# A decoder step on eight cores: summing the squares of x on VectorE, with one product with the ones on TensorE

## The chip, the cores and the metric

The kernel runs on the 8 cores of one Trainium2 chip, as one program whose cores share nothing but memory bandwidth: each takes one eighth of a prompt (128 of 1024 positions, with all positions before them for the keys) and one of eight decoding samples. The metric is the device time of the slowest core, in microseconds (us), as the median of several runs.

## The reference

One layer of a decoder with two parallel head groups, a state-space group and a latent attention group. What matters here is its beginning, a norm of x over its 1024 columns and one projection:

```python
def rmsnorm(x, g):
    xf = x.astype(jnp.float32)
    r = lax.rsqrt(jnp.mean(xf * xf, axis=-1, keepdims=True) + EPS)
    return (xf * r * g.astype(jnp.float32)).astype(x.dtype)

def project(x, g, w):
    return jnp.split(rmsnorm(x, g) @ w, IN_SPLITS, axis=-1)
```

The rest (convolution, scan, attention over the prompt and over a paged cache, output projection, a gated feed-forward network) follows in later blocks, which the change does not touch.

## The kernel before

Three blocks follow each other, each ended by a barrier of all engines: `project_block` (norm, input projection, convolution), `keys_block` (keys, values, scan, the cached pages) and `finish_block` (attention, output projection, feed-forward). The order within an engine is the order in which its instructions are written; semaphores set it between engines.

The change is in the stage of `project_block` that loads x. x comes transposed, in KD = 8 chunks of 128 partitions (128 of the 1024 model columns) by TOKS = 1042 positions, into four buffers `x_raw` (chunk k into buffer k % 4; in the trace `e_raw`). Of each chunk are made:

- `x_hi` (ScalarE, L310): x times the gain, rounded to the float format in which TensorE multiplies fast;
- `x_lo` (VectorE, L397): what the rounding left;
- `sq` (two buffers, in the trace also `e_raw`): its square divided by 1024. Chunks with odd k are squared by ScalarE (L309), those with even k by VectorE (L394).

TensorE adds the squares over the partitions and over the chunks: for each chunk it multiplies the 128 x 128 ones with `sq`, in three pieces of 348, 348 and 346 columns into three PSUM banks, and accumulates over k (L482; `c["ones"]` is part of `g_con` in the trace). This product is in full float32, and each of its matmuls is recorded as two. A square's buffer is free again when `sq_used` says so. Then ScalarE takes the logarithm of the three pieces (L315) and the exponential (L319), and VectorE refines the result (L167 to L169) to `rbc`, the reciprocal root for each position.

SyncE issues the loads: the gain, chunk 0, the constants (with the ones), chunks 1 to 3, and chunk k from 4 on as soon as `x_lo` of chunk k - 4 is done (L250). Behind each of chunks 4 to 7 it issues a block of weights (L244), and then the small tensors. ScalarE and VectorE split the first four blocks of weights as they split x, behind chunks 4 to 7: `high` (L301) and `low` (L386).

TensorE's queue holds the 24 matmuls of L482, and then the projections (`products`, L475): for each of the nine tiles of positions first the latent, rotary and step-size columns, then six tiles of the convolution's columns, then the query latents and gates. Each product is made of three matmuls (hi times hi, hi times lo, lo times hi). The first ones need `x_hi`, `x_lo` and the weights, not the norm; `rbc` is needed at L500, behind the third tile, where 18 matmuls of one column turn it into a column. POOL clears a strip of `e_raw` (L273) when the squares have been used.

Of the kernel before, what the change touches and what calls it, by code (L numbers as in the profile page):

```python
# [18 lines left out]
ALU = mybir.AluOpType  # L19
ACT = mybir.ActivationFunctionType  # L20
# [4 lines left out]
D = 1024  # L25
KD = D // P
# [153 lines left out]
def project_block(nc, a, g, ps):  # L180
# [6 lines left out]
    S = Sems(nc, "p_")  # L187
    c = g.c
# [13 lines left out]
    XR = 4  # L202
    x_raw, sq = [g.raw[:, i, 1:RAWW] for i in range(XR)], [g.raw[:, XR + i, 1:RAWW] for i in range(2)]

    acc, th = [nc.alloc_sbuf_tensor_at(f"p_{n}", [P, TOKS], F32, offset=g.wup_at + 4 * KV * WUP * i) for i, n in enumerate(("acc", "th"))]
# [3 lines left out]
    pieces = [(5 + i, slice(i * third, min((i + 1) * third, TOKS))) for i in range(3)]  # L209
# [27 lines left out]
    with nc.Block() as block:  # L237
# [28 lines left out]
        @block.gpsimd  # L266
        def _(pool):
            pool.memset(g.ckv[:, 0, :], 0.0)
            pool.memset(g.lss[:, :], 1.0)
            pool.memset(rstd[:, 0:1], 1.0).then_inc(S["cleared"], 1)  # L270
            pool.wait_ge(S["x_lo_done"], KD)
            pool.wait_ge(S["sq_used"], KD)
            pool.memset(g.raw[:, :, 0:HALO], 0.0).then_inc(S["halo_cleared"], 1)  # L273

            chain = Chain(S["pool_chain"])
            pool.wait_ge(S["kv_taken"], NT)
            pool.wait_ge(S["smalls"], 16 * len(g.smalls))
            x1, x2 = g.ckv[:, :, KL:KL + HALF], g.ckv[:, :, KL + HALF:KL + ROPE]
            co, si = g.rope[:, :, 0:HALF], g.rope[:, :, HALF:ROPE]
            for dst, by1, by2, op in ((g.kr[:, :, 0:HALF], co, si, ALU.subtract), (g.kr[:, :, HALF:ROPE], si, co, ALU.add)):  # L280
                pool.tensor_tensor(out=krp[0], in0=x1, in1=by1, op=ALU.mult)
                chain(pool, pool.tensor_tensor(out=krp[1], in0=x2, in1=by2, op=ALU.mult))
                chain(pool, pool.tensor_tensor(out=dst, in0=krp[0], in1=krp[1], op=op))
            pool.tensor_tensor(out=krq, in0=g.kr[:, :, :], in1=g.kr[:, :, :], op=ALU.mult).then_inc(S["krq_done"], 1)

        @block.scalar
        def _(act):
# [15 lines left out]
            act.wait_ge(S["gain"], 16)  # L303
            for k in range(KD):
                act.wait_ge(S[f"x{k % XR}"], 16 * (k // XR + 1))
                if k % 2 == 1:
                    if k >= 2:
                        act.wait_ge(S["sq_used"], k - 1)
                    act.activation(sq[k % 2], x_raw[k % XR], ACT.Square, scale=D ** -0.5).then_inc(S["sq_odd"], 1)  # L309
                act.activation(x_hi[:, k, :], x_raw[k % XR], ACT.Copy, scale=attn_g[:, k:k + 1]).then_inc(S["x_hi_done"], 1)  # L310
                if k >= KD - 4:
                    high(k - KD + 4)
            act.wait_ge(S["sq_used"], KD)
            for bank, cols in pieces:
                act.activation(rbc[:, cols], ps[:, bank, 0:cols.stop - cols.start], ACT.Ln, bias=c["eps"]).then_inc(S["ss_ln"], 1)  # L315

# [28 lines left out]
            for j, count in enumerate(UNITS_AHEAD):  # L345
                for _ in range(count):
                    high(next(ahead))
                cols = conv_cols[j]
# [29 lines left out]
        def _(dve):  # L378
# [9 lines left out]
            dve.wait_ge(S["gain"], 16)  # L388
            for k in range(KD):
                dve.wait_ge(S[f"x{k % XR}"], 16 * (k // XR + 1))  # L390
                if k % 2 == 0:
                    if k >= 2:
                        dve.wait_ge(S["sq_used"], k - 1)
                    dve.scalar_tensor_tensor(out=sq[k % 2], in0=x_raw[k % XR], scalar=1.0 / D, in1=x_raw[k % XR], op0=ALU.mult,  # L394
                                             op1=ALU.mult).then_inc(S["sq_even"], 1)
                dve.wait_ge(S["x_hi_done"], k + 1)
                dve.scalar_tensor_tensor(out=x_lo[:, k, :], in0=x_raw[k % XR], scalar=attn_g[:, k:k + 1], in1=x_hi[:, k, :].bitcast(F32),  # L397
                                         op0=ALU.mult, op1=ALU.subtract).then_inc(S["x_lo_done"], 1)
                if k >= KD - 4:
                    low(k - KD + 4)  # L400
# [9 lines left out]
            for j, count in enumerate(UNITS_AHEAD):  # L410
# [7 lines left out]
                if j < CT - 1:  # L418
                    for i, (_, cols) in enumerate(pieces):
                        lo, to = max(cols.start, T0), HALO + META - T0  # L420
                        ins = dve.tensor_tensor(out=g.raw[:, j, lo + to:cols.stop + to], in0=ps[:, bank_of(j, i), lo - cols.start:cols.stop - cols.start],
                                                in1=rbc[:, lo:cols.stop], op=ALU.mult)
                else:
                    n = OWN + 4
                    ins = dve.tensor_tensor(out=g.raw[:, j, RAWW - n:RAWW], in0=ps[:, bank_of(j, 1), 0:n],
                                            in1=rbc[:, TOKS - n:TOKS], op=ALU.mult)
                ins.then_inc(S["xbc_taken"], 1)

                cols = conv_cols[j]
# [3 lines left out]
                for s in range(1, 4):  # L433
                    dve.wait_ge(S[f"tap{s - 1}"], j + 1)
                    dve.scalar_tensor_tensor(out=acc[:, 0:n], in0=g.raw[:, j, cols.start - 3 + s:cols.stop - 3 + s], scalar=g.cw[:, j, s:s + 1],
                                             in1=acc[:, 0:n], op0=ALU.mult, op1=ALU.add).then_inc(S[f"tap{s}"], 1)
# [4 lines left out]
                                         op1=ALU.mult).then_inc(S["conv_silu"], 1)  # L441
# [26 lines left out]
        @block.tensor  # L468
        def _(pe):
            def products(dst, w, k, cols, wcols, first, last, turned=False):  # L470

                slot = w % SLOTS
                for m, (x, u) in enumerate(((x_hi, w_hi), (x_hi, w_lo), (x_lo, w_hi))):
                    xs, ws = x[:, k, cols], u[slot][:, wcols]
                    ins = pe.matmul(dst, *((ws, xs) if turned else (xs, ws)), start=first and m == 0, stop=last and m == 2)  # L475
                return ins

            pe.wait_ge(S["consts"], 16)
            for k in range(KD):
                pe.wait_ge(S["sq_odd" if k % 2 else "sq_even"], k // 2 + 1)  # L480
                for bank, cols in pieces:
                    ins = pe.matmul(ps[:, bank, 0:cols.stop - cols.start], c["ones"], sq[k % 2][:, cols], start=(k == 0), stop=(k == KD - 1))  # L482
                ins.then_inc(S["sq_used"], 1)
            for t in range(NT):
                R = rows(t)
                if t >= 4:
                    pe.wait_ge(S["kv_taken"], t - 3)
                for m in range(4):
                    if t == 0:
                        pe.wait_ge(S["lo_done"], at_unit["kv", m] + 1)  # L490
                        pe.wait_ge(S["x_lo_done"], 2 * m + 2)
                    for i in range(2):
                        k = 2 * m + i
                        ins = products(ps[0:R, kv_bank(t), 0:NKV], at_unit["kv", m], k, cols_of(t), slice(i * NKV, (i + 1) * NKV), k == 0, k == KD - 1)
                ins.then_inc(S["kv_ready"], 1)
                if t == 2:

                    pe.wait_ge(S["rbc_done"], len(pieces))
                    for u in range(NT):
                        ins = pe.matmul(ps[0:rows(u), 2, u:u + 1], rbc[0:1, cols_of(u)], c["ones"][0:1, 0:1], start=True, stop=True)  # L500
                    ins.then_inc(S["rcol_ready"], 1)
            for j in range(CT):
                n = at_unit["xbc", j]
                pe.wait_ge(S["lo_done"], n + 1)
                if j == 1:
                    pe.wait_ge(S["kv_taken"], NT)
                    pe.wait_ge(S["rstd_done"], 1)
                if j >= 2:
                    pe.wait_ge(S["xbc_taken"], j - 1)
                parts = [cols for _, cols in pieces] if j < CT - 1 else [slice(0, T0), slice(TOKS - OWN - 4, TOKS)]  # L510
                for i, cols in enumerate(parts):
                    bank = bank_of(j, i)
                    for k in range(KD):
                        ins = products(ps[:, bank, 0:cols.stop - cols.start], n, k, cols, slice(k * P, (k + 1) * P), k == 0, k == KD - 1, turned=True)
                ins.then_inc(S["xbc_ready"], 1)
            for kind, name, count in (("q", "q_ready", QL), ("z", "z_ready", SW)):
                for m in range(4):
                    n = at_unit[kind, m]
                    pe.wait_ge(S["lo_done"], n + 1)
                    for t, zb, qb in z_tiles:  # L520
                        if kind == "q" and m == 0 and t == 0:
                            pe.wait_ge(S["xbc_taken"], CT - 1)
                        for i in range(2):
                            k = 2 * m + i
                            ins = products(ps[0:rows(t), zb if kind == "z" else qb, 0:count], n, k, cols_of(t), slice(i * count, (i + 1) * count),
                                           k == 0, k == KD - 1)
                    ins.then_inc(S[kind + "_used"] if m < 3 else S[name], 1)
# [1543 lines left out]
```

## Time and profile before

| what | us |
|---|---|
| median of 3 runs | 560.33 |
| lowest, highest | 559.27, 560.42 |
| span of the profiled execution, slowest core (core 3) | 557.7 |
| spans of the eight cores | 550.3 to 557.7 |
| PE (matmul) busy | 516.2 (93%) |
| DVE busy | 309.3 (55%) |
| ACT busy | 247.1 (44%) |
| POOL busy | 17.3 (3%) |

The span runs from the first to the last instruction of a core. The profiled execution has no time of its own beside its span; the span is 2.6 us under the median of the runs, which also count what lies before and after it. Busy shares are averages over the whole span; what counts for the change is the first 35 us, where the load of x, ScalarE, VectorE and PE follow each other.

### The profile page before, as it was taken

What the parts mean: (1) busy time and instruction counts of PE and PEld (TensorE: products, weight loads), DVE (VectorE), ACT (ScalarE), POOL (GpSimd) and SP (SyncE); (2) the same over time, 40 slices, a digit from 0 to 9 for tenths busy, and PEclk for the clock granted to TensorE, in tenths of its full rate; (3) what the DMA queues carried; (4) which work ended last, traced back from release to release, by engine and by line L of the source; (5) the groups of instructions that cost most, each with busy time, mean ns of one, the idle gap of its engine ahead of it and who ended that gap; (6) DMA issues with size and microseconds to landing.
All of it is one profiled execution on the core that took longest, in us unless ns stands there. A gap on an engine that the chain in (4) does not pass through costs nothing. (4 is left out here: it accounts for less than half of the span.)

```text
span 557.7 us, 7506 instructions; the slowest of 8 cores (550.3 to 557.7 us)
## 1 busy us (share of the span) xinstructions
PE 516.2 (93%) x2872; PEld 385.9 (69%) x2872; DVE 309.3 (55%) x568; ACT 247.1 (44%) x456; POOL 17.3 (3%) x38
## 2 busy tenths in 40 slices
PE   3799999999799996999998959999989999999996
PEld 2489999998446875888885636884356666666663
DVE  2860037676727363565756363443568667767733
ACT  3734323244537463534441213333277566566631
POOL 0000300000060100000000000000000000000000
PEclk9998999997979997999997986999989999999999
DMA  7851001135299300000000008992004667777400
GB/s 221 246 184 44 2 28 30 48 81 155 85 137 219 39 0 11 0 1 2 10 1 0 1 11 262 320 338 100 1 0 152 226 242 260 260 243 254 175 2 38
DMA packets 14160, 61.76 MB, mean 111 GB/s; under 512 B 5591, under 2 KB 6377, under 8 KB 10475
## 3 DMA queue, kind: packets, MB, share of 16 engines
q1 hardware_dynamic: 13404, 56.56, 31.5%
q0 software_dynamic: 720, 4.72, 4.3%
q8 instruction: 23, 0.38, 0.3%
q14 instruction: 13, 0.11, 0.1%
HBM read 60.30 MB, written 0.98 MB: 110 GB/s over the span
## 5 line engine op out<-in xcount | busy, mean ns | idle before, releaser
L1614 DVE TENSOR_TENSOR f_w_lo<-f_wgu,f_w_hi 128x1024 fp32r<-128x1024 f32 x44 | 53.2, 1222 | 17.4 <-ACT f_w_hi L1517 17.4
L1517 ACT ACTIVATE f_w_hi<-f_wgu 128x1024 fp32r<-128x1024 f32 x44 | 45.7, 1054 | 27.7 <-PE ps L1821 27.7
L475 PE MATMUL ps<-p_x_hi,p_w_lo 128*128 128x348 f32 (+3 forms) x136 | 43.8, 322 | 0.0
L475 PE MATMUL ps<-p_x_hi,p_w_hi 128*128 128x348 f32 (+3 forms) x136 | 43.7, 321 | 0.0
L475 PE MATMUL ps<-p_x_lo,p_w_hi 128*128 128x348 f32 (+3 forms) x136 | 43.7, 321 | 0.0
L1819 PE MATMUL ps<-f_w_hi,f_nT_hi 128*128 128x512 f32 x88 | 37.2, 423 | 2.0 <-issue 2.0
L1174 PE MATMUL ps<-e_wup_hi,k_latT_hi 128*128 128x512 f32 (+1 forms) x80 | 36.1, 451 | 0.0
L1614 DVE TENSOR_TENSOR f_w_lo<-f_wdn,f_w_hi 128x1024 fp32r<-128x1024 f32 x22 | 26.8, 1225 | 16.2 <-ACT f_w_hi L1517 15.7
L1821 PE MATMUL ps<-f_w_lo,f_nT_hi 128*128 128x512 f32 x88 | 35.5, 404 | 0.0
L1820 PE MATMUL ps<-f_w_hi,f_nT_lo 128*128 128x512 f32 x88 | 35.2, 400 | 0.0
L475 PE MATMUL ps<-p_w_hi,p_x_hi 128*128 128x296 f32 (+5 forms) x104 | 34.9, 336 | 0.0
L475 PE MATMUL ps<-p_w_lo,p_x_hi 128*128 128x296 f32 (+5 forms) x104 | 34.5, 332 | 0.0
L475 PE MATMUL ps<-p_w_hi,p_x_lo 128*128 128x296 f32 (+5 forms) x104 | 34.4, 331 | 0.0
L1175 PE MATMUL ps<-e_wup_lo,k_latT_hi 128*128 128x512 f32 (+1 forms) x80 | 33.3, 416 | 0.0
L1176 PE MATMUL ps<-e_wup_hi,k_latT_lo 128*128 128x512 f32 (+1 forms) x80 | 33.3, 416 | 0.0
L482 PE MATMUL ps<-e_raw,g_con 128*128 128x348 f32 (+1 forms) x48 | 18.4, 544 | 12.8 <-DMA g_con<-consts 9.2
L1517 ACT ACTIVATE f_w_hi<-f_wdn 128x1024 fp32r<-128x1024 f32 x22 | 23.0, 1057 | 12.1 <-PE ps L1821 12.1
L475 PEld LDWEIGHTS ps<-p_x_lo,p_w_hi 128*128 128x128 f32 x136 | 26.5, 195 | 0.0
L475 PEld LDWEIGHTS ps<-p_x_hi,p_w_lo 128*128 128x128 f32 x136 | 26.5, 195 | 0.0
L475 PEld LDWEIGHTS ps<-p_x_hi,p_w_hi 128*128 128x128 f32 x136 | 26.5, 195 | 0.0
L1819 PEld LDWEIGHTS ps<-f_w_hi,f_nT_hi 128*128 128x128 f32 x88 | 17.0, 193 | 13.7 <-issue 9.8
L968 DVE TENSOR_REDUCE k_dks<-k_ksq 128x8 f32<-128x512 f32 x33 | 22.6, 685 | 3.4 <-ACT k_ksq L792 1.6
(430 smaller groups left out, 1110.1 us busy)
## 6 DMA issues: line engine op xcount, KB each, us to landing
f_wgu<-w_gu SPq DMA_DIRECT2D x11, 2048.0 KB, 12.3
f_wdn<-w_dn SPq DMA_DIRECT2D x11, 1024.0 KB, 7.2
e_raw<-xT SPq DMA_DIRECT2D x8, 521.0 KB, 8.3
f_wout<-w_out SPq DMA_DIRECT2D x1, 4096.0 KB, 18.4
e_heads_a<-w_units SPq DMA_DIRECT2D x6, 512.0 KB, 5.5
p_raw_w<-w_units SPq DMA_DIRECT2D x3, 512.0 KB, 3.9
p_raw_q<-w_units SPq DMA_DIRECT2D x3, 512.0 KB, 4.7
e_heads_a<-w_uq SPq DMA_DIRECT2D x1, 1152.0 KB, 6.1
```

Source lines behind the costliest of these rows:

```text
L475: ins = pe.matmul(dst, *((ws, xs) if turned else (xs, ws)), start=first and m == 0, stop=last and m == 2)
L482: ins = pe.matmul(ps[:, bank, 0:cols.stop - cols.start], c["ones"], sq[k % 2][:, cols], start=(k == 0), stop=(k == KD - 1))
L968: dve.tensor_reduce(dks[:, t, :], ksq[t % 2][:, :, :], AXX, ALU.add).then_inc(S["dks_done"], 1)
L1174: pe.matmul(dst, latT_hi[slot][:, j, 0:R], wup_hi[:, j, cols], start=(j == 0), stop=False)
L1175: pe.matmul(dst, latT_hi[slot][:, j, 0:R], wup_lo[:, j, cols], start=False, stop=False)
L1176: ins = pe.matmul(dst, latT_lo[slot][:, j, 0:R], wup_hi[:, j, cols], start=False, stop=(j == KV - 1))
L1517: act.activation(w_hi[n % SLOTS][:, :], raw_unit(u), ACT.Copy).then_inc(S["hi_done"], 1)
L1614: dve.tensor_tensor(out=w_lo[n % SLOTS][:, :], in0=raw_unit(units[n]), in1=w_hi[n % SLOTS][:, :].bitcast(F32), op=ALU.subtract).then_inc(S ...
L1819: pe.matmul(dst, x_hi, w_hi[slot][:, cols], start=first, stop=False)
L1820: pe.matmul(dst, x_lo, w_hi[slot][:, cols], start=False, stop=False)
L1821: return pe.matmul(dst, x_hi, w_lo[slot][:, cols], start=False, stop=last)
```

## The change

All eight chunks are squared by ScalarE. VectorE copies the square of chunk 0 into the tile `th` (1042 columns of float32, otherwise used later in the block) and adds the other seven to it. TensorE multiplies the ones with `th` once, in three matmuls, when all eight are in. ScalarE's logarithm waits for that product, POOL's clearing for the last addition, and a square's buffer is free when VectorE has added it. In the changed kernel the lines behind the edits stand one or two lower.

```diff
@@ -269,7 +269,7 @@
             pool.memset(g.lss[:, :], 1.0)
             pool.memset(rstd[:, 0:1], 1.0).then_inc(S["cleared"], 1)
             pool.wait_ge(S["x_lo_done"], KD)
-            pool.wait_ge(S["sq_used"], KD)
+            pool.wait_ge(S["sq_added"], KD)
             pool.memset(g.raw[:, :, 0:HALO], 0.0).then_inc(S["halo_cleared"], 1)
 
             chain = Chain(S["pool_chain"])
@@ -303,14 +303,13 @@
             act.wait_ge(S["gain"], 16)
             for k in range(KD):
                 act.wait_ge(S[f"x{k % XR}"], 16 * (k // XR + 1))
-                if k % 2 == 1:
-                    if k >= 2:
-                        act.wait_ge(S["sq_used"], k - 1)
-                    act.activation(sq[k % 2], x_raw[k % XR], ACT.Square, scale=D ** -0.5).then_inc(S["sq_odd"], 1)
+                if k >= 2:
+                    act.wait_ge(S["sq_added"], k - 1)
+                act.activation(sq[k % 2], x_raw[k % XR], ACT.Square, scale=D ** -0.5).then_inc(S["sq_made"], 1)
                 act.activation(x_hi[:, k, :], x_raw[k % XR], ACT.Copy, scale=attn_g[:, k:k + 1]).then_inc(S["x_hi_done"], 1)
                 if k >= KD - 4:
                     high(k - KD + 4)
-            act.wait_ge(S["sq_used"], KD)
+            act.wait_ge(S["ss_ready"], 1)
             for bank, cols in pieces:
                 act.activation(rbc[:, cols], ps[:, bank, 0:cols.stop - cols.start], ACT.Ln, bias=c["eps"]).then_inc(S["ss_ln"], 1)
 
@@ -388,11 +387,12 @@
             dve.wait_ge(S["gain"], 16)
             for k in range(KD):
                 dve.wait_ge(S[f"x{k % XR}"], 16 * (k // XR + 1))
-                if k % 2 == 0:
-                    if k >= 2:
-                        dve.wait_ge(S["sq_used"], k - 1)
-                    dve.scalar_tensor_tensor(out=sq[k % 2], in0=x_raw[k % XR], scalar=1.0 / D, in1=x_raw[k % XR], op0=ALU.mult,
-                                             op1=ALU.mult).then_inc(S["sq_even"], 1)
+                dve.wait_ge(S["sq_made"], k + 1)
+                if k == 0:
+                    dve.tensor_copy(th[:, :], sq[0]).then_inc(S["sq_added"], 1)
+                else:
+                    dve.wait_ge(S["sq_added"], k)
+                    dve.tensor_tensor(out=th[:, :], in0=th[:, :], in1=sq[k % 2], op=ALU.add).then_inc(S["sq_added"], 1)
                 dve.wait_ge(S["x_hi_done"], k + 1)
                 dve.scalar_tensor_tensor(out=x_lo[:, k, :], in0=x_raw[k % XR], scalar=attn_g[:, k:k + 1], in1=x_hi[:, k, :].bitcast(F32),
                                          op0=ALU.mult, op1=ALU.subtract).then_inc(S["x_lo_done"], 1)
@@ -476,11 +476,10 @@
                 return ins
 
             pe.wait_ge(S["consts"], 16)
-            for k in range(KD):
-                pe.wait_ge(S["sq_odd" if k % 2 else "sq_even"], k // 2 + 1)
-                for bank, cols in pieces:
-                    ins = pe.matmul(ps[:, bank, 0:cols.stop - cols.start], c["ones"], sq[k % 2][:, cols], start=(k == 0), stop=(k == KD - 1))
-                ins.then_inc(S["sq_used"], 1)
+            pe.wait_ge(S["sq_added"], KD)
+            for bank, cols in pieces:
+                ins = pe.matmul(ps[:, bank, 0:cols.stop - cols.start], c["ones"], th[:, cols], start=True, stop=True)
+            ins.then_inc(S["ss_ready"], 1)
             for t in range(NT):
                 R = rows(t)
                 if t >= 4:
```

On VectorE, in the stage that loads x, from the first weight's low part on (`p_th` is the sum, `e_raw` x or its square, `p_x_lo` and `p_w_lo` the low parts). Before:

```order
L386 TENSOR_TENSOR p_w_lo_55<-p_raw_w,p_w_hi_49 128x592
L397 SCALAR_TENSOR_TENSOR p_x_lo<-e_raw,p_attn_g,p_x_hi 128x1042
L386 TENSOR_TENSOR p_w_lo_56<-p_raw_q,p_w_hi_50 128x592
L394 SCALAR_TENSOR_TENSOR e_raw<-e_raw 128x1042
L397 SCALAR_TENSOR_TENSOR p_x_lo<-e_raw,p_attn_g,p_x_hi 128x1042
L386 TENSOR_TENSOR p_w_lo_57<-e_heads_a,p_w_hi_51 128x592
L397 SCALAR_TENSOR_TENSOR p_x_lo<-e_raw,p_attn_g,p_x_hi 128x1042
L386 TENSOR_TENSOR p_w_lo_58<-e_heads_a,p_w_hi_52 128x592
```

and in the changed kernel:

```order
L385 TENSOR_TENSOR p_w_lo_55<-p_raw_w,p_w_hi_49 128x592
L395 TENSOR_TENSOR p_th<-p_th,e_raw 128x1042
L397 SCALAR_TENSOR_TENSOR p_x_lo<-e_raw,p_attn_g,p_x_hi 128x1042
L385 TENSOR_TENSOR p_w_lo_56<-p_raw_q,p_w_hi_50 128x592
L395 TENSOR_TENSOR p_th<-p_th,e_raw 128x1042
L397 SCALAR_TENSOR_TENSOR p_x_lo<-e_raw,p_attn_g,p_x_hi 128x1042
L385 TENSOR_TENSOR p_w_lo_57<-e_heads_a,p_w_hi_51 128x592
L395 TENSOR_TENSOR p_th<-p_th,e_raw 128x1042
L397 SCALAR_TENSOR_TENSOR p_x_lo<-e_raw,p_attn_g,p_x_hi 128x1042
L385 TENSOR_TENSOR p_w_lo_58<-e_heads_a,p_w_hi_52 128x592
```

In this stretch (chunks 5 to 7) one operation on squares has become three; over the stage four have become eight, the first of them the copy, one ahead of each `x_lo`. The last one, of chunk 7, stands ahead of chunk 7's `x_lo`.

On PE, at the start of the block. Before, the last rows of the sums of squares and the first of the projections:

```order
L482 MATMUL ps<-e_raw,g_con 128x348 x2
L482 MATMUL ps<-e_raw,g_con 128x346
L475 MATMUL ps<-p_w_hi_49,p_x_hi 18x296
```

and in the changed kernel, where these are the first rows of all:

```order
L481 MATMUL ps<-p_th,g_con 128x348 x2
L481 MATMUL ps<-p_th,g_con 128x346
L475 MATMUL ps<-p_w_hi_49,p_x_hi 18x296
```

Before, eight such groups stood there; now it is one, and the projections still stand behind it.

## Rows read from the trace of the kernel before

**Rows 1.** Spans and mean granted TensorE clock of the cores.

```profile
core 1: 552.0 us, clock 0.963
...
core 3: 557.7 us, clock 0.954
...
core 7: 550.3 us, clock 0.966
```

**Rows 2.** PE's waits on core 3 (waiting line, releaser: us in total, times, longest).

```profile
PE ps L482 <- DMA g_con<-consts: 9.2, 1, 9.2
...
PE ps L482 <- DVE e_raw L394: 3.5, 2, 2.3
```

**Rows 3.** Groups of PE, core 3, stretch 30 to 116 us (busy, mean ns | idle before).

```profile
L475 PE MATMUL ps<-p_w_hi,p_x_hi 128*128 128x296 f32 (+1 forms) x72 | 22.5, 313 | 0.0
```

**Rows 4.** Timeline, core 3 (start us, us, engine, line, operation, [idle before]).

```profile
9.24 5.32 PE L482 MATMUL ps<-e_raw,g_con 128*128 128x348 f32 x12 [9.24 <-DMA g_con<-consts]
...
10.56 0.34 PEld L482 LDWEIGHTS ps<-e_raw,g_con 128*128 128x128 f32 x1 [0.24 <-issue]
11.08 1.07 ACT L309 ACTIVATE e_raw<-e_raw 128x1042 f32<-128x1042 f32 x1 [3.53 <-DMA e_raw<-xT]
11.14 0.34 PEld L482 LDWEIGHTS ps<-e_raw,g_con 128*128 128x128 f32 x1 [0.24 <-issue]
...
14.53 1.24 DVE L394 SCALAR_TENSOR_TENSOR e_raw<-e_raw 128x1042 f32<-128x1042 f32 x1
...
15.68 2.55 DVE L397 SCALAR_TENSOR_TENSOR p_x_lo<-e_raw,p_attn_g,p_x_hi 128x1042 fp32r<-128x1042 f32 x2
...
18.26 0.33 SPq L250 DMA_DIRECT2D e_raw<-xT  x1
...
19.30 1.30 DVE L397 SCALAR_TENSOR_TENSOR p_x_lo<-e_raw,p_attn_g,p_x_hi 128x1042 fp32r<-128x1042 f32 x1
...
20.52 0.77 DVE L386 TENSOR_TENSOR p_w_lo<-p_raw_w,p_w_hi 128x592 fp32r<-128x592 f32 x1
...
23.77 0.77 DVE L386 TENSOR_TENSOR p_w_lo<-p_raw_q,p_w_hi 128x592 fp32r<-128x592 f32 x1
...
24.45 1.24 DVE L394 SCALAR_TENSOR_TENSOR e_raw<-e_raw 128x1042 f32<-128x1042 f32 x1
...
25.75 5.46 PE L482 MATMUL ps<-e_raw,g_con 128*128 128x348 f32 x12 [2.28 <-DVE e_raw L394]
26.05 1.07 ACT L309 ACTIVATE e_raw<-e_raw 128x1042 f32<-128x1042 f32 x1 [1.38 <-DMA e_raw<-xT]
...
31.25 1.43 ACT L315 ACTIVATE p_rbc<-ps,g_con 128x348 f32<-128x348 f32 x3 [2.48 <-PE ps L482]
```

**Rows 5.** Timeline, core 1, first and last piece of the same stretch.

```profile
11.62 1.07 ACT L309 ACTIVATE e_raw<-e_raw 128x1042 f32<-128x1042 f32 x1 [3.47 <-DMA e_raw<-xT]
...
25.66 3.77 PE L482 MATMUL ps<-e_raw,g_con 128*128 128x348 f32 x12 [1.53 <-DVE e_raw L394]
...
29.47 1.44 ACT L315 ACTIVATE p_rbc<-ps,g_con 128x348 f32<-128x348 f32 x3 [1.03 <-PE ps L482]
```

**Rows 6.** Timeline, core 5, the same two operations of ScalarE.

```profile
12.63 1.07 ACT L309 ACTIVATE e_raw<-e_raw 128x1042 f32<-128x1042 f32 x1 [3.77 <-DMA e_raw<-xT]
...
32.52 1.44 ACT L315 ACTIVATE p_rbc<-ps,g_con 128x348 f32<-128x348 f32 x3 [2.25 <-PE ps L482]
```

**Rows 7.** Groups of DVE, all of core 3.

```profile
L386 DVE TENSOR_TENSOR p_w_lo<-p_raw_w,p_w_hi 128x1024 fp32r<-128x1024 f32 x3 | 3.7, 1224 | 2.1 <-ACT p_w_hi L301 2.1
...
L950 DVE COPY k_latn<-e_ckv 18x256 f32<-18x256 f32 x1 | 0.3, 271 | 0.0
```

**Rows 8.** Windows, core 2: us, PE busy (matmuls), granted clock, DMA share, GB/s.

```profile
15.00:16.00 1.00, 1.00 (x3) 1.00 0.86 337
```

**Rows 9.** The same view, core 3, 42 to 48 us.

```profile
42.00:48.00 6.00, 6.00 (x35) 0.72 0.28 91
```

**Rows 10.** The same view, core 1.

```profile
42.00:48.00 6.00, 6.00 (x46) 1.00 0.03 12
```

## The prediction

> **What bounds the kernel now.** I read the spans of the cores first, then PE's waits, then the timeline of the first 35 us. The spans [rows 1] show that the slowest core is core 3 with 557.7 us, and that the cores differ by 7.4 us, with the mean granted clock in the same order as the spans of cores 3, 1 and 7. The waits [rows 2] show where PE stands still at the start: 9.2 us until the constants have come, then 3.5 us for squares from VectorE. The group of projection matmuls [rows 3] has no idle time at all from 30 to 116 us. From the first projection matmul on, PE has no gap in this block, so whatever delays that first matmul delays the block by the same amount, and the later blocks each start behind a barrier of all engines. The quantity to predict is therefore the moment at which PE has finished the sums of squares, because the projection matmuls stand right behind them in its queue.
>
> Before the change that moment is fixed by the last chunk. On core 3 [rows 4] ScalarE begins to square chunk 7 at 26.05, when its transfer lands; PE's last run of twelve pieces (two chunks, three matmuls each, every matmul recorded as two pieces) begins at 25.75 and ends 5.46 us later, at 31.21; the logarithm on ScalarE that waits for it begins at 31.25.
>
> **The change, part by part.** Removed: four squares on VectorE, L394, 1.24 us each. Added: on ScalarE four more squares of 1.07 us; on VectorE a copy and seven additions of 1042 columns. On PE 21 of 24 matmuls (42 of 48 pieces) go away, and the other three wait for the last addition. Nothing is added to a DMA queue, but the loads of chunks 4 to 7 wait for x_lo of four chunks earlier.
>
> An addition of this size does not occur in the trace. The nearest row is a subtraction of two SBUF tiles of 1024 columns, 1224 ns [rows 7]; the square with two tensor inputs over 1042 columns takes 1.24 us [rows 4]. I take 1.24 us, and from the timeline 1.15 us as the distance to the next start (14.53 to 15.68); the next x_lo is 1.22 us behind an x_lo (19.30 to 20.52), and what follows a weight's low part is 0.68 us behind it (23.77 to 24.45) [rows 4]. The copy of chunk 0 is bounded by the same 1.24 us above and, below, by 0.27 us, the copy of 256 columns [rows 7]. It costs nothing: it runs at about 7.5 us, and VectorE has nothing else before chunk 1 lands at 11.08. If it lasted the full 1.24 us, it would delay x_lo of chunk 0 and with it the load of chunk 4 by about 1 us, which lands well before it is needed.
>
> Now VectorE's chain on core 3. Chunk 1 is squared from 11.08 to 12.15; add 0.1 us for the hand-over. From there VectorE has six additions (chunks 1 to 6), six x_lo and three low parts of weights ahead of the last addition: 6 x 1.15 + 6 x 1.22 + 3 x 0.68 = 16.26 us. The last addition then starts at 12.25 + 16.26 = 28.51 and ends at 29.75. ScalarE has the squares ready in time: its part for a chunk, a square and an x_hi of about 1.1 us each, is shorter than VectorE's 2.4, and the last square, if chunk 7 lands as before, ends at 27.12. Chunk 7's load is issued about 1.2 us later than now, since x_lo of chunk 3 ends at 19.45 and not 18.2; even landing 1.2 us later it gives a square at 28.4, so **VectorE, not the transfer, sets the end**.
>
> PE starts 0.06 us behind the last addition (as 24.45 + 1.24 to 25.75), at 29.81. It has done nothing before, so it runs at the lower of its levels: its first run of twelve pieces takes 5.32 us, and its first pieces follow each other at 0.58 us (10.56, 11.14) [rows 4]. Six pieces at 0.58 are 3.48 us, so the sums end at 33.3 instead of 31.2: **+2.1 us on core 3**. Behind them the projection matmuls may still run at half rate for a while: the first run on core 3 must have come to full rate in its second half (twelve pieces at 0.58 would be 7.0 us, and it took 5.32), but core 2, which started at 10.93, still has only three pieces in the window 15 to 16 us [rows 8], some 5 us after. So 0 to 2 us of projections at half rate, which loses half of that, 0 to 1.0 us, or up to 1.2 with the end of the window; I take 0.6. Before, core 3 came out of the sums at full rate. Core 3's sum is +2.7 us.
>
> The Trainium skill's page "TensorE: Matmul & The Clock Gate", Part 1, says that the engine is throttled by default and that activity releases the throttle; that speaks against collecting all the work behind a long idle time. The rows agree with it in the first run of core 3.
>
> Counted the same way on other cores, the end of the sums is the start of chunk 1's square + 22.25 us (1.07 + 0.1 + 16.26 + 1.24 + 0.06 + 3.48, and 0.04 to the logarithm). Core 1: 11.62 + 22.25 = 33.87 against 29.47 [rows 5], +4.4, because its last run before the change was at full rate, twelve pieces in 3.77 us. Core 5: 12.63 + 22.25 = 34.88 against 32.52 [rows 6], +2.4. Core 3 is +2.1 by the same count. With the 0.6 the cores lose 2.7 to 5.0 us. The time is that of the slowest core. If that stays core 3, which already had a late start, the time grows by 2.7; if a core such as core 1 takes its place with a bad later stretch, by more. I take 3.2.
>
> The profiled execution's span is 557.7 us and the median of the runs 560.33, so 2.6 us lie around the span if it was such a run; the change does not touch them. Forecast: 560.33 + 3.2 = **563.5 us** (span about 560.9).
>
> **Rivals.** A difference of 0.2%, 1.1 us, is about what a measurement of this kernel can tell from no change; the bounds are 559.2 and 561.4 us.
>
> 1. *Longer.* The slowest core is one that lost most, and chunk 7 lands last on top. Core 1's 4.4 + the 1.2 of a longer half-rate stretch gives +5.6, 565.9 us. For it: core 1's last run at full rate. Against: core 1 has 5.7 us in hand to core 3 [rows 1]. Chance 0.20.
>
> 2. *The additions do not bind.* If VectorE took an addition in about half the time of a two-input operation (the only fast row is the copy, 271 ns for 256 columns), its chain would catch up with the squares. The last addition would end about 0.7 us behind the square of chunk 7, at 27.9, the sums at 31.4, +0.2, and with half-rate projections +0.8: 561.1 us, no change that can be told. Against: every row with two SBUF inputs has about 1.2 us for some 1000 columns. Also in here: some slack further on that takes in the delay, against which stands the 0.0 of [rows 3]. Chance 0.10.
>
> 3. *Faster: later half-rate stretches fall away.* Between 42 and 48 us, behind 18 one-column matmuls, core 3 drops to a clock of 0.72 and does 35 matmuls [rows 9], where core 1 at 1.00 does 46 [rows 10]; eleven matmuls at 6.0 / 46 = 0.13 us are 1.4 us. Which cores drop differs, so it seems to hang on when the work falls. With starts displaced by 3 us, the slowest core could be spared such stretches. It decides from three spared stretches on: +2.7 - 4.3 = -1.6, 558.7 us. Against: the three runs of the kernel before lie within 1.2 us, so the slowest of eight cores seldom escapes. Chance 0.04.
>
> 4. *The TensorE clock is already up.* If the three matmuls ran at full rate, 6 x 0.29 = 1.7 us (half of 0.58), the sums on core 3 would end at 31.5, +0.3, and 560.6 to 562 us. Against: the first run on core 3. It is part of case 2's chance.
>
> **How the numbers follow.** The forecast, VectorE's chain and then the sums at half rate, has 0.66, and its own range is 561.6 (core 3, +2.1 and a little less for the hand-overs) to 565.0 (+4.4 and a short half-rate stretch). Case 1 has 0.20, case 2 with 4 has 0.10, case 3 has 0.04. To leave out no more than 2 in 10, the range goes from 561.3 to 566.3: it loses most of cases 2 and 3 and the tail of case 1. Faster by over 0.2%: case 3, 0.04. Within 0.2%: case 2 and the low edge of the forecast, 0.10. Slower: the rest, 0.86.
>
> **What would show it.** In the new profile: VectorE without idle time from about 12.2 to 29.7 us, its last addition ending near 29.8 on core 3's pattern, and additions of 1.24 us (case 2 if 0.7). ScalarE's squares each done ahead of their additions. PE's first matmul near 29.8, with six pieces at 0.58 us, and the logarithm at 33.3 to 34.9 over the cores. Projection matmuls with no idle time after it. The forecast is wrong if the logarithm starts before 32 us, if VectorE idles for a square or a transfer ahead of the last addition, or if the logarithm is late as computed and the span is not longer.

## The result

| | before | changed |
|---|---|---|
| first comparison: median of 20 runs each, us | 559.56 | 561.68 |
| ratio, 95% interval | | 1.0038 (1.0024 to 1.0052) |
| second comparison: median, us (33 and 13 runs) | 558.69 | 561.45 |
| ratio, 95% interval | | 1.0045 (1.0030 to 1.0061) |
| second comparison: mean span over the cores, us | 552.9 | 556.4 |
| second comparison: slowest core's span, mean over the runs, us | 556.9 | 559.4 |

The changed kernel is slower, by 2.1 us (0.38%) and 2.5 us (0.45%) in the two comparisons, going by the ratios. Medians take in a few runs in which a die was disturbed; the ratios, the last two lines and all means below leave those out. The average core loses more, 3.5 us, than the slowest one.

The profile of the changed kernel, first the spans and granted clocks of some cores:

```profile
core 0: 550.7 us, clock 0.972
core 1: 554.4 us, clock 0.969
core 2: 559.8 us, clock 0.960
...
core 4: 559.8 us, clock 0.960
```

Cores 2 and 4 are the slowest with 559.8 us against 557.7 [rows 1]. Core 0 is the fastest, 9.1 us ahead, with the highest clock. The rows that follow are of core 4. PE's waits (in all, times, longest), which answer to [rows 2]:

```profile
PE ps L481 <- DVE p_th L395: 30.4, 1, 30.4
PE ps L1735 <- PEq L150: 5.9, 1, 5.9
```

PE no longer waits for the constants and now and then for a square: it does nothing for 30.4 us, and what ends that is an addition on VectorE. The later waits, such as the 5.9 us at a barrier, are there before too. From its first projection on it has no idle time in this block, as in [rows 3]:

```profile
L475 PE MATMUL ps<-p_x_hi,p_w_lo 128*128 128x348 f32 (+1 forms) x104 | 33.5, 322 | 0.0
```

The timeline of core 4, for comparison with [rows 4]:

```profile
8.22 0.70 DVE L392 COPY p_th<-e_raw 128x1042 f32<-128x1042 f32 x1 [8.22 <-ACT e_raw L308]
...
11.60 1.07 ACT L308 ACTIVATE e_raw<-e_raw 128x1042 f32<-128x1042 f32 x1 [2.46 <-DMA e_raw<-xT]
...
12.76 1.25 DVE L395 TENSOR_TENSOR p_th<-p_th,e_raw 128x1042 f32<-128x1042 f32 x1 [2.29 <-ACT e_raw L308]
...
13.93 1.30 DVE L397 SCALAR_TENSOR_TENSOR p_x_lo<-e_raw,p_attn_g,p_x_hi 128x1042 fp32r<-128x1042 f32 x1
...
19.99 0.33 SPq L250 DMA_DIRECT2D e_raw<-xT  x1
...
26.25 1.07 ACT L308 ACTIVATE e_raw<-e_raw 128x1042 f32<-128x1042 f32 x1 [0.59 <-DMA e_raw<-xT]
...
28.35 0.77 DVE L385 TENSOR_TENSOR p_w_lo<-e_heads_a,p_w_hi 128x592 fp32r<-128x592 f32 x1
...
29.04 1.24 DVE L395 TENSOR_TENSOR p_th<-p_th,e_raw 128x1042 f32<-128x1042 f32 x1
...
30.43 3.81 PE L481 MATMUL ps<-p_th,g_con 128*128 128x348 f32 x6 [30.43 <-DVE p_th L395]
31.14 0.34 PEld L481 LDWEIGHTS ps<-p_th,g_con 128*128 128x128 f32 x1 [0.24 <-issue]
...
31.72 0.34 PEld L481 LDWEIGHTS ps<-p_th,g_con 128*128 128x128 f32 x1 [0.24 <-issue]
...
33.53 0.96 PE L475 MATMUL ps<-p_w_hi,p_x_hi 128*18 128x296 f32 x1
...
34.28 1.43 ACT L314 ACTIVATE p_rbc<-ps,g_con 128x348 f32<-128x348 f32 x3 [5.31 <-PE ps L481]
```

Read it from the last line up: the logarithm at 34.28 waits for the product, whose six pieces take 3.81 us at 0.58 us each (31.14 to 31.72); the product waits for the addition that ends at 30.28; that addition was not waiting for its square, which ScalarE began at 26.25 and finished 1.7 us before, but for VectorE itself. Between 12.76 and 30.28 us VectorE has no idle time. Its waits up to 31 us say the same:

```profile
DVE p_th L392 <- ACT e_raw L308: 8.2, 1, 8.2
DVE p_th L395 <- ACT e_raw L308: 2.3, 1, 2.3
DVE p_x_lo L397 <- ACT p_x_hi L309: 0.2, 1, 0.2
```

All three lie before 13 us. Over the eight cores, from two profiles of each kernel, with the times at which each stretch begins or ends (mean of the cores, us from the span's start):

| | before | changed | shift |
|---|---|---|---|
| logarithm starts | 30.76, 30.93 | 34.48, 33.97 | +3.4 |
| one-column matmuls start (behind the third tile) | 40.44, 40.61 | 44.55, 44.27 | +3.9 |
| last projection ends | 149.06, 149.04 | 152.21, 151.73 | +2.9 |
| span | 553.60, 553.99 | 557.16, 556.87 | +3.2 |

Two things happen behind the logarithm. First 0.5 us more are lost: the first projections still run at half rate (0.96 us for the first one in the timeline). Then 1.0 us is **given back** in the stretch that rival 3 of the prediction named. PE windows, core 4 and then core 0 of the changed kernel:

```profile
48.00:54.00 6.00, 6.00 (x47) 1.00 0.00 1
```

```profile
48.00:54.00 6.00, 6.00 (x39) 0.83 0.00 0
```

Core 0 falls to half rate there, core 4 does not. In the two profiles before the change 12 of 16 cores had that half-rate stretch, 3.4 us long, and each of them took 109.0 us from the one-column matmuls to the last projection, where the others took 107.5 or less: it costs 1.5 us ([rows 9] against [rows 10]). After the change 3 of 16 cores had it. Two of these three, core 0 among them, still needed only 107.4 us, as a stretch near 130 us was shorter on them.

### The profile page after: what moved, and what is told of

Read it like the earlier page. It is cut to its first block and busy times, and to the rows that moved or that the text cites. A ratio compares the mean times of both kernels' runs of the same rounds, so it can differ in the third digit from the quotient of the medians.

```text
span 559.8 us, 7433 instructions; the slowest of 8 cores (550.7 to 559.8 us)
## 1 busy us (share of the span) xinstructions
PE 500.8 (89%) x2830; PEld 375.9 (67%) x2830; DVE 313.3 (56%) x572; ACT 250.7 (45%) x460; POOL 17.3 (3%) x38
## 5 line engine op out<-in xcount | busy, mean ns | idle before, releaser
L475 PE MATMUL ps<-p_w_hi,p_x_hi 128*128 128x296 f32 (+5 forms) x104 | 34.9, 336 | 0.0
L1174 PE MATMUL ps<-e_wup_lo,k_latT_hi 128*128 128x512 f32 (+1 forms) x80 | 33.4, 418 | 0.0
L1175 PE MATMUL ps<-e_wup_hi,k_latT_lo 128*128 128x512 f32 (+1 forms) x80 | 33.3, 416 | 0.0
L481 PE MATMUL ps<-p_th,g_con 128*128 128x348 f32 (+1 forms) x6 | 3.8, 808 | 30.4 <-DVE p_th L395 30.4
```

What stands on the lines that cost most here:

```text
L1174: pe.matmul(dst, latT_hi[slot][:, j, 0:R], wup_lo[:, j, cols], start=False, stop=False)
L1175: ins = pe.matmul(dst, latT_lo[slot][:, j, 0:R], wup_hi[:, j, cols], start=False, stop=(j == KV - 1))
```

## The experiments

Each was timed beside the kernel before; the second profile of the kernel before is a single execution. "Mean of the cores" is the mean of the eight spans over the runs; the kernel before stands at 553.2 beside experiments 1 to 4, at 552.9 beside 5 to 7 and at 553.8 beside 8.

**1. ScalarE squares all eight chunks; nothing else of the change.**

```diff
-                if k % 2 == 1:
-                    if k >= 2:
-                        act.wait_ge(S["sq_used"], k - 1)
-                    act.activation(sq[k % 2], x_raw[k % XR], ACT.Square, ...
+                if k >= 2:
+                    act.wait_ge(S["sq_used"], k - 1)
+                act.activation(sq[k % 2], x_raw[k % XR], ACT.Square, ...
...
-                if k % 2 == 0:
...
-                    dve.scalar_tensor_tensor(out=sq[k % 2], in0=x_raw[k % XR], ...
```

> The kernel before with one part of the change alone: ScalarE squares all eight chunks, TensorE still multiplies each with the ones. Theory (VectorE's additions and the late half-rate burst cause the loss): without additions VectorE has 4 x 1.15 us less to do than before, the sums end about 1.8 to 2.9 us behind the square of chunk 7 (27.2 to 28.6 us), so the logarithm starts near 29 to 30.5 us over the cores (30.8 on average before) and the time is 0.5 to 1.5 us under before. Rival (ScalarE, squaring all eight, is what is late): the logarithm is as late as in the changed kernel, 33.4 to 35.7 us, and the time is 2 us over before.

Measured: ratio 0.9974 (0.9953 to 0.9995), mean of the cores 551.6, 1.6 us under before; the logarithm starts at 29.5 us on average. Timeline of core 1, around the last two chunks:

```profile
26.02 2.02 PE L476 MATMUL ps<-e_raw,g_con 128*128 128x348 f32 x6 [0.58 <-ACT e_raw L308]
...
27.13 1.30 DVE L391 SCALAR_TENSOR_TENSOR p_x_lo<-e_raw,p_attn_g,p_x_hi 128x1042 fp32r<-128x1042 f32 x1 [0.61 <-ACT p_x_hi L309]
...
27.52 1.06 ACT L308 ACTIVATE e_raw<-e_raw 128x1042 f32<-128x1042 f32 x1
...
28.63 2.02 PE L476 MATMUL ps<-e_raw,g_con 128*128 128x348 f32 x6 [0.58 <-ACT e_raw L308]
...
29.73 1.30 DVE L391 SCALAR_TENSOR_TENSOR p_x_lo<-e_raw,p_attn_g,p_x_hi 128x1042 fp32r<-128x1042 f32 x1 [0.61 <-ACT p_x_hi L309]
...
30.69 1.44 ACT L314 ACTIVATE p_rbc<-ps,g_con 128x348 f32<-128x348 f32 x3 [0.47 <-PE ps L476]
```

VectorE finishes chunk 6 at 28.43 and then waits for ScalarE, ScalarE squares chunk 7 at 27.52, PE multiplies it at 28.63 at full rate, and the logarithm follows 2.1 us behind the square. VectorE is also rid of its four squares here. ScalarE's share of the change is a gain; the loss lies in the rest.

**2. The four low parts of weights behind the last addition.** In the changed kernel:

```diff
-                if k >= KD - 4:
-                    low(k - KD + 4)
+            for n in range(4):
+                low(n)
```

> The changed kernel with the low parts of the first four weights on VectorE moved behind the loop, so three of them (2.0 us) no longer stand ahead of the last addition. Theory (VectorE's queue sets when the last addition comes): the last addition starts as soon as chunk 7's square is there, 0.9 to 1.7 us earlier than in the changed kernel, PE's product and the logarithm likewise, and the time is about 1.3 us less than the changed kernel's. Rival (the transfer of chunk 7 sets it): nothing moves.

Measured: ratio 1.0000 (0.9985 to 1.0015), mean of the cores 554.2. Timeline of core 2:

```profile
26.45 1.07 ACT L308 ACTIVATE e_raw<-e_raw 128x1042 f32<-128x1042 f32 x1 [0.20 <-DMA e_raw<-xT]
...
27.61 1.25 DVE L395 TENSOR_TENSOR p_th<-p_th,e_raw 128x1042 f32<-128x1042 f32 x1 [0.26 <-ACT e_raw L308]
...
29.00 3.81 PE L481 MATMUL ps<-p_th,g_con 128*128 128x348 f32 x6 [29.00 <-DVE p_th L395]
...
29.98 0.77 DVE L385 TENSOR_TENSOR p_w_lo<-p_raw_w,p_w_hi 128x592 fp32r<-128x592 f32 x1
...
32.85 1.43 ACT L314 ACTIVATE p_rbc<-ps,g_con 128x348 f32<-128x348 f32 x3 [3.69 <-PE ps L481]
```

The last addition now waits 0.26 us for the square, and starts as soon as it is there. On average it ends and PE starts at 28.7 us, against 30.7 and 30.2 in the two profiles of the changed kernel. That is 1.5 to 2.0 us earlier, so the chunks landed early enough to let most of the 2.0 us through. The gain in the mean over the cores is 2.2 to 2.7 us, more than the 1.3 expected and somewhat more than the shift of the start; what makes up the rest is not shown. VectorE's queue is the larger part of the loss.

**3. TensorE kept at work while VectorE adds.** In the changed kernel, with results that are overwritten:

```diff
+            for k in range(1, KD):
+                pe.wait_ge(S["sq_added"], k)
+                for bank, cols in pieces:
+                    pe.matmul(ps[:, bank, 0:cols.stop - cols.start], c["ones"], g.con[:, 0:cols.stop - cols.start], start=True, stop=True)
             pe.wait_ge(S["sq_added"], KD)
```

> The changed kernel with three filler products on constants on TensorE behind each of the first seven additions (their result is overwritten). Theory (TensorE comes to its burst at half rate): the last addition ends where it did in the changed kernel, but the six pieces of the product follow each other at 0.29 us and not 0.58, and the first projections run at full rate: the logarithm starts 1.8 us earlier and the time is 1.8 to 2.4 us less than the changed kernel's, about that of before. Rival (the rate of the burst is hidden, or the rate does not depend on what TensorE did before): pieces at 0.58 us still, or no change in time.

Measured: ratio 1.0029 (1.0007 to 1.0051), mean of the cores 555.0. Timeline of core 0:

```profile
27.25 2.02 PE L482 MATMUL ps<-g_con 128*128 128x348 f32 x6 [1.03 <-DVE p_th L395]
...
29.01 1.24 DVE L395 TENSOR_TENSOR p_th<-p_th,e_raw 128x1042 f32<-128x1042 f32 x1
...
30.30 2.02 PE L485 MATMUL ps<-p_th,g_con 128*128 128x348 f32 x6 [1.03 <-DVE p_th L395]
...
32.36 1.43 ACT L314 ACTIVATE p_rbc<-ps,g_con 128x348 f32<-128x348 f32 x3 [3.53 <-PE ps L485]
```

The product takes 2.02 us instead of 3.4 to 3.8, and the logarithm comes 2.1 us behind the end of the addition, where it was 4.0 us in the timeline of core 4 above. On average it starts at 32.1 us, 1.9 to 2.4 us earlier than in the changed kernel, where 1.8 was expected. The mean over the cores is 1.4 to 1.9 us less. The time was to fall by 1.8 to 2.4 us, to about that of before; this missed, as it is still 0.29% (1.6 us) over before, against 2.1 to 2.5, and the interval overlaps with the changed kernel's. Five of eight cores show the later half-rate stretch again, which takes about 0.6 us of the gain back (five eighths against three sixteenths of 1.5 us).

**4. The product behind the first tile's projections.** In the changed kernel:

```diff
-            pe.wait_ge(S["sq_added"], KD)
-            for bank, cols in pieces:
...
+                if t == 0:
+                    pe.wait_ge(S["sq_added"], KD)
+                    for bank, cols in pieces:
...
```

> The changed kernel with the one product put behind the projections of the first tile of positions, which need only chunks and weights. Theory (the projections' start is what the loss is made of, since they have no gap later): the tile's 24 matmuls run while VectorE still adds, the other tiles start near 34 to 35 us and not at 37 to 38, and the time is 2 to 3 us less than the changed kernel's, at or below before. Rival (the norm's chain of logarithm, exponential and refinement becomes the bound, since TensorE wants it behind the third tile): TensorE waits for it ahead of its 18 one-column matmuls, and the gain is under 1 us.

A miss for both: ratio 1.0050 (1.0032 to 1.0067), mean of the cores 557.4, no gain, and TensorE never waited for the norm. PE pieces of core 0:

```profile
23.17 0.41 PE L475 MATMUL ps<-p_w_hi,p_x_hi 128*18 128x296 f32 x1 [23.17 <-DVE p_w_lo L385]
...
29.23 0.43 PE L475 MATMUL ps<-p_w_hi,p_x_hi 128*18 128x296 f32 x1 [1.39 <-DVE p_w_lo L385]
...
32.29 0.43 PE L475 MATMUL ps<-p_w_hi,p_x_hi 128*18 128x296 f32 x1 [1.39 <-DVE p_w_lo L385]
...
33.75 2.56 PE L494 MATMUL ps<-p_th,g_con 128*128 128x348 f32 x6
...
42.96 2.07 PE L500 MATMUL ps<-g_con,p_rbc 1*18 1x1 f32 x18
```

The tile's four parts start each when VectorE has made a low part, 3.06 us apart, each at half rate; the last of them starts at 32.3, when the low part that stands behind the last addition is done, and the product at 33.8, still at half rate at first. The one-column matmuls begin at 43.4 us on average, 0.9 to 1.2 us earlier than in the two profiles of the changed kernel, and five of eight cores then have the later half-rate stretch. Nothing of the gain is left at the end. The early projections are only worth something if VectorE and the clock let them be.

**5. Experiments 2 and 3 together.**

> The changed kernel with both: the four low parts behind the loop and the filler products. Theory (the loss is VectorE's queue plus the half-rate burst, and nothing else): the last addition starts about 2.0 us and the product's six pieces take 1.7 us less than in the changed kernel, the logarithm starts at 30.5 to 31.2 us on average, as before the change (30.8), and the mean over the cores is within 0.7 us of before. Rival (the two parts overlap, or a further loss sits elsewhere): mean over the cores over 1 us above before.

Measured: ratio 1.0008 (0.9991 to 1.0025), mean of the cores 553.3, 0.4 us over before; the logarithm starts at 31.0 us on average. The forecast held. So the two parts, VectorE's queue and the half-rate burst, make up the loss, within that 0.4 us.

**6. All squares on ScalarE, and the first tile's projections in TensorE's gaps.** On top of experiment 1:

```diff
                 ins.then_inc(S["sq_used"], 1)
+                for m in {5: (0,), 6: (1, 2), 7: (3,)}.get(k, ()):
+                    ins = kv_products(0, m)
...
-                for m in range(4):
+                for m in range(4) if t else ():
...
```

> All squares on ScalarE with TensorE multiplying each chunk (as in the first experiment), and the projections of the first tile of positions put into TensorE's gaps between the last chunks. Theory (TensorE's start of the dense stretch decides, and gaps that are filled keep its rate up): the second tile of positions starts about 2 us earlier than in the first experiment, and mean over the cores and time are 1.5 to 2.2 us less than there, 3 to 4 us under before. Rival (filled gaps bring a half-rate start, as when the product stood behind the first tile): less than 1 us under the first experiment.

Measured: ratio 0.9951 (0.9934 to 0.9969), mean of the cores 550.7, 2.2 us under before and 0.6 to 0.9 us under experiment 1 (by the differences to before, or as they stand). It is the fastest version here. Timeline of core 0 (PE and the logarithm):

```profile
21.27 2.02 PE L485 MATMUL ps<-e_raw,g_con 128*128 128x348 f32 x6 [0.62 <-ACT e_raw L308]
...
22.86 0.56 PE L469 MATMUL ps<-p_w_hi,p_x_hi 128*18 128x296 f32 x1
...
23.93 1.96 PE L485 MATMUL ps<-e_raw,g_con 128*128 128x348 f32 x6
...
27.02 0.31 PE L469 MATMUL ps<-p_w_hi,p_x_hi 128*18 128x296 f32 x1 [0.32 <-DVE p_w_lo L385]
...
27.84 1.92 PE L485 MATMUL ps<-e_raw,g_con 128*128 128x348 f32 x6
...
29.80 1.43 ACT L314 ACTIVATE p_rbc<-ps,g_con 128x348 f32<-128x348 f32 x3 [1.53 <-PE ps L485]
```

The first tile's parts fill what were gaps, at full rate, and the one-column matmuls start at 37.9 us on average against 39.1 in experiment 1. That is 1.3 us and not 2, as TensorE still pauses for low parts. The forecast of 1.5 to 2.2 us under experiment 1 missed: by the mean the gain is under 1 us, which the rival named, by the two ratios it is 1.3 us. The rival's reason does not hold either: the rate was full.

**7. The one-column products spread out**, in the kernel before: two behind each of the last four chunks of the third tile, one in the fourth.

```diff
+                        j = 8 * t + k - 20
...
+                        for u in range(2 * j, min(2 * j + 2, NT)) if j >= 0 else ():
+                            one = pe.matmul(ps[0:rows(u), 2, u:u + 1], rbc[0:1, cols_of(u)], ...
```

> The kernel before with the nine one-column products no longer in one row behind the third tile but two behind each of the last four chunks of it and one in the fourth tile. Theory (the row of one-column matmuls is what brings the half-rate stretch some 2 us later, which five of eight cores show before the change and one of eight after it): hardly any core shows it, the projections from there to their end take 107.5 us on every core and not 109.0 on five of eight, and the mean over the cores is about 1 us under before. Rival (the stretch comes from something else, such as how long TensorE has been running): the same share of cores shows it.

A miss. Ratio 1.0024 (1.0006 to 1.0042), mean of the cores 554.9, 2.0 us over before. Seven of eight cores show a half-rate stretch, and on six of them it is 6.8 us long instead of 3.4. PE windows of core 2 and of core 4, the only one without:

```profile
42.00:50.00 8.00, 8.00 (x36) 0.57 0.16 57
```

```profile
42.00:50.00 8.00, 8.00 (x58) 1.00 0.23 72
```

The row of one-column matmuls as such is not what brings the stretch. (The counts in this expectation were rough: by the spacing of the projection matmuls it is six of eight cores before the change and two of eight after it.)

**8. The product done twice**, in the changed kernel, and **a second profile of the kernel before** (one execution).

```diff
-            for bank, cols in pieces:
+            for bank, cols in pieces * 2:
```

> The changed kernel with its one product done twice in a row (same result), so that TensorE has twelve pieces and not six ahead of the projections. In the profiles so far a core that still ran its first projections at half rate never showed the half-rate stretch of 3.4 us some 13 us later, and most cores that came to full rate before them did. Theory (the two exclude each other, so the changed kernel gets back about a microsecond later on): here all cores reach full rate inside the twelve pieces, none has a half-rate projection behind them, and the later stretch shows on four or more of eight cores; the projections start about 1.7 us and end about 2 us later than in the changed kernel. Rival (the later stretch is rare in the changed kernel for another reason, such as the few matmuls ahead of 30 us): it shows on no more than two of eight cores.

> The kernel before once more, for a second profile of its eight cores. Theory: the half-rate stretch behind the one-column matmuls shows on four or more of the eight cores, as on six in the first profile, and the logarithm starts between 29 and 33 us. Rival (the first profile was an odd one): on two or fewer.

Measured: ratio 1.0105 (1.0073 to 1.0136), mean of the cores 559.7. No core has a half-rate projection right behind the product, and seven of eight have the later stretch; on core 4:

```profile
48.00:54.00 6.00, 6.00 (x34) 0.72 0.30 88
```

The second profile of the kernel before (559.48 us) shows it on six of eight cores, with logarithms from 29.0 to 32.6 us. The forecast of the times was too low: the product takes 6.2 us on average and not 5.3, since its pieces went over from 0.58 to 0.29 us only 2.8 us (core 7) to 6.1 us (cores 0 and 6) after PE's start, and the mean is 5.9 us over before, where the changed kernel's is 3.5.

**The changed kernel again**, beside experiments 5 to 7:

> The changed kernel once more, on the same chip and beside the same runs of the kernel before as the other kernels of this group. So far the mean over the cores rose by 3.7 us but the slowest core by 2.1 us in the comparison with before. Theory (all cores lose 3 to 4 us at the start, and the slowest core of eight loses less than the mean, since it is one that had a late or half-rate start before): mean over the cores up 3.2 to 4.0, the time up 2.0 to 3.2. Rival (the cores lose only about 2 us, and the profiles were of late ones): mean up by about 2.

Measured: ratio 1.0045 (1.0030 to 1.0061). The mean over the cores rose by 3.5 us and the slowest core by 2.5 us, as expected. Before the change the slowest core stands 4.0 us over the mean, after it 3.0. The profiles say where the slowest core loses less. These are means of the slowest cores of each kernel's two profiles (before: cores 3 and 6; changed: cores 2 and 4, which are equal, and core 3), in us:

| slowest cores | before | changed | shift |
|---|---|---|---|
| logarithm starts | 31.3 | 34.2 | +2.9 |
| one-column matmuls start | 41.0 | 44.3 | +3.3 |
| last projection ends | 150.0 | 151.8 | +1.8 |
| span | 557.7 | 559.8 | +2.1 |

Both slowest cores before had the half-rate stretch behind the one-column matmuls, and none of the three in the changed kernel did: they get back the whole 1.5 us. Which core is the slowest is settled mostly later. From the last projection to the end the cores take 400 to 408 us, 404.7 on average before and 405.0 after the change, and the slowest core of every profile is one of those with 407.7 to 408.0. What gives a core this long rest was not tried.

## Why the prediction held, and where its sizes were off

- **VectorE sets the end.** As written: six additions, six x_lo, three low parts. On core 4 the square of chunk 1 starts at 11.60; 11.60 + 1.07 + 0.1 + 16.26 = 29.03, and the last addition starts at 29.04. On the 16 cores of the two profiles this count is right within 0.03 us each time, so it is no accident of one core. Additions take 1.24 us. Experiments 1 and 2 show it by taking the additions, or the low parts, away.
- **The copy costs nothing.** It took 0.70 us, between the bounds, and lies in idle time.
- **Chunk 7's load.** Issued 1.7 us later than on core 3 before (19.99 against 18.26; forecast 1.2, and chunk 1 had landed 0.5 later here), it landed by 26.25 and delayed nothing.
- **The burst runs at half rate.** As written, and somewhat longer: 3.81 us on core 4 and not 3.48. It was also 0.15 us behind the addition and not 0.06. By the Trainium skill's page "TensorE: Matmul & The Clock Gate", Part 1, activity is what releases the throttle. The trace and experiment 3 agree, with 2.02 us for the same product behind filler work.
- **The logarithm** was to start at 33.3 to 34.9 us; it did so at 33.4 to 35.7. The shift of the mean was +3.4 us (forecast: +2.1 to +4.4).
- **Half-rate projections**: 0.6 was taken, 0.5 measured.
- **The sum.** Here the terms were off. The forecast took +3.2 for the slowest core, measured are 2.1 and 2.5. The term that was missing is the later half-rate stretch: the sum put it at nothing, and it gave back 1.0 us on average and 1.5 us on the slowest cores. It stood as rival 3, which was priced only as three stretches at once on the slowest core and given 0.04, where one stretch less on most cores is the rule. Against it, the shift ahead of that was too small for a slowest core: 3.3 us up to the one-column matmuls where core 3's own count gave 2.7, as chunk 1's square starts at 11.4 to 11.6 on these cores and not at 11.1, and the product takes 0.4 us more with its hand-over. The step from 2.7 to 3.2, towards cores such as core 1, was a guess. So the errors partly cancel.
- **The time.** The changed kernel's 561.68 us is 1.8 us under the forecast and only 0.4 us above the lower end of the range. 1.1 us of that is the sum, the other 0.8 the base: 560.33 us was the median of 3 runs, and 20 runs gave 559.56.
- **Rivals.** Case 1 did not come: in the changed kernel's profiles the slowest cores are 2.9 us late at the logarithm and not 4.4, and chunk 7 delays nothing. Case 2 is out: the additions take the full time, and no slack takes in the delay before the end of the block apart from the clock's. Case 4 is out on the chip as the kernel stands; with filler it is true.

## What to carry to other kernels

Work that is taken off an engine with gaps gave nothing back here, and when it is handed to an engine in whose queue the last chunk's chain already runs, every instruction ahead of the last one counts: here 21 matmuls less on TensorE went with a logarithm 3.4 us later and a kernel 2.1 to 2.5 us slower. An accumulation that can follow its input chunk by chunk is better left so than gathered for the end, on TensorE doubly, as the gathered burst comes to it after idle time. With several cores, follow the mean and the slowest core separately, and through to the end of the block: here the slowest cores lost 3.3 us at the start and had 1.5 us back before the last projection, where the mean lost 3.9 and had 1.0 back.

## What the runs showed of the hardware

- A half-rate stretch right behind the product and the later one, some 13 us on, did not occur together. In the profiles of the changed kernel and of experiments 2 and 4, none of the 22 cores that still ran projections at half rate right behind the product had the later stretch, and nine of the other ten had it; with the product twice (experiment 8) all eight had come to full rate before the projections, and seven had it. A start at full rate does not bring it by itself: with full rate at the first projections it came on three, five, five and four of eight cores in experiments 1, 3, 5 and 6. What decides about the later stretch is not settled: it is not the one-column matmuls standing in one row (experiment 7), and it was not tried to take them out.
- After 30 us without a matmul, full rate came 2.8 to 6.1 us after the first one in experiment 8, different from core to core, with the pieces of the product following each other without a pause. The profile's granted clock reads 1.00 in windows in which the pieces still follow each other at the half-rate distance, as in [rows 8]; for the first burst the spacing is what tells.
